# Weight transfers of 4 MB in the FFN, first key halves between the quarters of x

**Profiler page.** How to read it: one execution, slowest core, us unless ns; L and a number is a source line. 1 busy time by engine, 2 the same in 40 slices (tenths; PEclk the granted TensorE clock), 3 DMA queues, 4 the chain that set the end, 5 groups by cost and what they waited for, 6 DMA issues and landing times.

```text
span 803.4 us, 10740 instructions; the slowest of 8 cores (795.8 to 803.4 us)
## 1 busy us (share of the span) xinstructions
PE 612.6 (76%) x4940; PEld 342.0 (43%) x4940; DVE 88.8 (11%) x202; ACT 59.4 (7%) x141; POOL 15.3 (2%) x29
## 2 busy tenths in 40 slices
PE   3999999999999999766566665666666666666564
PEld 2756765576766655332232322332232323222232
DVE  4151131212212201100000000000000000000002
ACT  4040010100001100000100000000000000000001
POOL 3200000000000000000000000000000000000000
PEclk7999999999999999999999999999999999999998
DMA  8999999999999999999999999999999999999993
GB/s 262 342 339 344 334 337 306 322 333 341 347 330 345 334 305 326 342 339 346 325 342 346 343 330 334 338 349 344 321 343 345 348 340 326 344 345 343 332 345 110
DMA packets 37883, 264.44 MB, mean 329 GB/s; under 512 B 4558, under 2 KB 4558, under 8 KB 6607
## 3 DMA queue, kind: packets, MB, share of 16 engines
q1 hardware_dynamic: 35973, 258.51, 95.2%
q0 software_dynamic: 1344, 4.01, 1.5%
q10 hardware_dynamic: 522, 1.25, 0.5%
HBM read 262.40 MB, written 1.34 MB: 328 GB/s over the span
## 4 chain that ended last, share of the span: by engine, by line
DMA 56%; PE 43%; SPq 0%; issue 0%; DVE 0%; ACT 0%; DVEq 0%
PE banks L973 42%; DMA weights_raw<-in_w_gate_up 31%; DMA weights_raw<-in_w_down 17%; DMA weights_raw<-in_w_out 5%; DMA weights_raw<-in_w_key 2%; PE banks L976 1%; SPq L403 0%; ACT y L636 0%; DVE y L770 0%; ACT y L628 0%; SPq L404 0%; DVE resid L925 0%; ACT rms L490 0%; ACT rms L491 0%; DVE rms L933 0%
## 5 line engine op out<-in xcount | busy, mean ns | idle before, releaser
L973 PE MATMUL banks<-weights_raw,area 128*40 128x256 f32 x2368 | 288.2, 386 | 167.7 <-DMA weights_raw<-in_w_gate_up 100.7
L973 PEld LDWEIGHTS banks<-weights_raw,area 128*40 128x40 f32 x2368 | 134.5, 117 | 316.9 <-DMA weights_raw<-in_w_gate_up 141.3
L973 PE MATMUL banks<-weights_raw,x_in 128*40 128x256 f32 (+2 forms) x1024 | 131.1, 425 | 0.9 <-DVE y L770 0.9
L973 PE MATMUL banks<-x_in,weights_raw 128*128 128x264 f32 x384 | 92.9, 402 | 11.5 <-DMA weights_raw<-in_w_key 11.5
L973 PEld LDWEIGHTS banks<-x_in,weights_raw 128*128 128x128 f32 x384 | 75.0, 198 | 28.5 <-DMA weights_raw<-in_w_key 12.2
L973 PEld LDWEIGHTS banks<-weights_raw,x_in 128*40 128x40 f32 (+2 forms) x1024 | 55.4, 115 | 43.0 <-issue 10.8
L875 DVE SCALAR_TENSOR_TENSOR y<-banks,rms,y 104x256 f32<-104x256 f32 x11 | 5.3, 484 | 377.2 <-PE banks L973 377.2
L973 PE MATMUL banks<-weights_raw,y 128*32 128x128 f32 (+2 forms) x416 | 30.0, 317 | 0.0
L973 PEld LDWEIGHTS banks<-weights_raw,y 128*32 128x32 f32 (+1 forms) x416 | 16.5, 112 | 19.4 <-issue 15.4
L605 ACT ACTIVATE y<-banks,rms 104x256 f32<-104x256 f32 x11 | 5.2, 476 | 206.9 <-PE banks L973 206.9
L973 PE MATMUL banks<-weights_raw,fox_in 128*40 128x256 f32 x128 | 14.8, 381 | 2.6 <-DMA weights_raw<-in_w_pb 2.6
(11 more groups left out here) (217 smaller groups left out, 205.5 us busy)
## 6 DMA issues: line engine op xcount, KB each, us to landing
weights_raw<-in_w_gate_up SPq DMA_DIRECT2D x88, 1024.0 KB, 22.8
weights_raw<-in_w_down SPq DMA_DIRECT2D x44, 1024.0 KB, 22.9
weights_raw<-in_w_gates SPq DMA_DIRECT2D x32, 1024.0 KB, 14.2
weights_raw<-in_w_fox SPq DMA_DIRECT2D x24, 1024.0 KB, 16.2
weights_raw<-in_w_gla SPq DMA_DIRECT2D x16, 1024.0 KB, 17.2
weights_raw<-in_w_out SPq DMA_DIRECT2D x16, 1024.0 KB, 22.4
weights_raw<-in_w_pa SPq DMA_DIRECT2D x8, 1024.0 KB, 14.7
weights_raw<-in_w_pb SPq DMA_DIRECT2D x8, 1024.0 KB, 11.1
```

The source lines that it names most:

```text
L973: return pe.matmul(out, lhsT, rhs, start=start, stop=stop, skip_group_check=True)
```

**Old kernel.**

| | before |
|---|---|
| time, median of 3 runs | 810.4 us (808.69 to 862.44) |
| the profiled execution's own time | 805.38 us |
| its span, slowest core | 803.4 us (cores 795.8 to 803.4) |
| TensorE busy | 612.6 us (76%) |
| VectorE, ScalarE, GpSimd busy | 88.8, 59.4, 15.3 us |
| moved by DMA | 264.44 MB, mean 329 GB/s |
| chain that ended last | DMA 56%, TensorE 43% |

**Computes.**

```python
z = rmsnorm(x, g_attn) @ w_in                      # D_MODEL 2048
gq, gk, gv, gr, ga1, fq, fk, fv, ff, gate_a, gate_b = jnp.split(z, offs, axis=-1)
o_gla = gla_chunked(gq, gk, gv, log_a, s0)         # 4 heads, gated linear attention
o_fox = fox_prompt(fq, fk, fv, lf)                 # 8 heads (samples: with a paged past)
o_gla = o_gla * lax.rsqrt(jnp.mean(o_gla * o_gla, axis=-1, keepdims=True) + EPS)
o_gla = (o_gla * g_gla_norm) * jax.nn.silu(gr)
merged = jax.nn.sigmoid(gate_a) * (o_gla @ w_pa) + jax.nn.sigmoid(gate_b) * (o_fox @ w_pb)
x = x + merged @ w_o
h = rmsnorm(x, g_ffn)
x = x + (jax.nn.silu(h @ w_gate) * (h @ w_up)) @ w_down    # D_FF 5632
y = rmsnorm(x, g_final)
```

**Modification.** The first four units come as single transfers of 512 KB, each behind a quarter of x; they are the first halves of keys 0 and 1, then their second halves. Then come the narrow weights and the rules (from SyncE's queue, not ScalarE's), pairs as before, and from the first FFN unit on transfers of eight units (4 MB, 32 KB in each partition), each issued when the eight units in its half of the ring are consumed; the last eight units come as four, two and two. All weights lie in two streams in memory, `w_turn` (those that differ between cores) and `w_all`, in the order of use. The residual's tokens are loaded later, by GpSimd. The sums over x move from unit 0/1 to 3/4, four warm-up products are added, and one product of 64 rows becomes two of 32.

```diff
-WARM = 5
+WARM = 9
...
-    units = [("key", n, i) for n in range(2) for i in range(2)]
+    units = [("key", n, i) for i in range(2) for n in range(2)]
...
+AT_FFN = PLAN.index(("block", J_FFN, 0))
+SINGLES = 4
+
+def by_turn(unit):
+    kind, n, _ = unit
+    return kind == "gv" or kind == "key" and n < GH or kind == "block" and (n == J_GQ or J_R <= n < J_GATE_A or J_PA <= n < J_PB)
+
+def transfers():
+    out = [(u, 1) for u in range(SINGLES)]
+    u = SINGLES
+    while u < UNITS:
+        n = 8 if AT_FFN <= u < UNITS - 8 else 4 if AT_FFN <= u < UNITS - 4 else 2
+        out.append((u, n))
+        u += n
+    return out
+
+TRANSFERS = transfers()
+ARRIVAL = {u: (first % RAW, sum(f % RAW == first % RAW and f <= first for f, _ in TRANSFERS)) for first, n in TRANSFERS for u in range(first, first + n)}
+PLACE = {first: sum(by_turn(v) == by_turn(PLAN[first]) for v in PLAN[:first]) for first, _ in TRANSFERS}
...
-AT_NARROW = 0
-AT_SUM = 1
-AT_JOIN = 3
+AT_NARROW = 3
+AT_SUM = 4
+AT_JOIN = AT_SUM + 3
...
+    def source(u, n):
+        at = P * WIDTH * PLACE[u]
+        return (w_turn if by_turn(PLAN[u]) else w_all)[at:at + P * WIDTH * n].rearrange("(p c) -> p c", p=P)
...
-            def load(u):
+            def load(u, n):
                 if u >= RAW:
-                    sp.wait_ge(on["units_done"], u - RAW + 2)
-                sp.dma_start(raw[:, u % RAW:u % RAW + 2, :].rearrange("p a b -> p (a b)"), source(u)).then_inc(landed[u % RAW // 2], 16)
-
-            for c in range(4):
-                sp.dma_start(x_raw[:, 4 * c:4 * c + 4, :], xT[:, 4 * c:4 * c + 4, :]).then_inc(on[f"x_landed_{c}"], 16)
+                    sp.wait_ge(on["units_done"], u - RAW + n)
+                s = u % RAW
+                sp.dma_start(raw[:, s:s + n, :].rearrange("p a b -> p (a b)"), source(u, n)).then_inc(landed[s], 16)
+
+            for u, n in TRANSFERS[:SINGLES]:
+                sp.dma_start(x_raw[:, 4 * u:4 * u + 4, :], xT[:, 4 * u:4 * u + 4, :]).then_inc(on[f"x_landed_{u}"], 16)
+                load(u, n)
             sp.dma_start(narrow_w, w_narrow).then_inc(on["narrow_landed"], 16)
-            for u in range(0, UNITS, 2):
-                load(u)
+            sp.dma_start(rules[:, :], rules_in).then_inc(on["rules_landed"], 16)
+            for u, n in TRANSFERS[SINGLES:]:
+                load(u, n)
...
             pool.dma_start(state_p, state_end[:, :]).then_inc(on["state_prompt_stored"], 16)
+            pool.dma_start(resid[:, :, :], x_tokens).then_inc(on["resid_landed"], 16)
...
-                if c == 2:
-                    act.dma_start(rules[:, :], rules_in).then_inc(on["rules_landed"], 16)
-                    act.dma_start(resid[:, :, :], x_tokens).then_inc(on["resid_landed"], 16)
...
-                    if u == KEY_END[n] + 1:
+                    if u == max(KEY_END[n] + 1, AT_SUM + 1):
...
-                pe.wait_ge(landed[u % RAW // 2], 16 * (u // RAW + 1))
+                slot, times = ARRIVAL[u]
+                pe.wait_ge(landed[slot], 16 * times)
...
-                            done = add(psum[HALF * m:HALF * m + ZDK, MORE, 0:DV], y[:, 2 * i + m, GH * OWN:MIX], weights(BLOCK * m, DV),
-                                       start=first, stop=last)
+                            for e in range(2):
+                                of = GH * OWN + 32 * e
+                                done = add(psum[strip(2 * m + e), MORE, 0:DV], y[:, 2 * i + m, of:of + 32], weights(BLOCK * m, DV),
+                                           start=first, stop=last)
```

More of the change, by code:

```diff
@@ L57 @@
 RAW = 16
-PAIRS = RAW // 2
 HALF = P // 2
@@ L220, in hybrid_step @@
 def hybrid_step(nc, xT, x_tokens, page_rows, row_in_page, cache_kT, cache_v, cache_lf, state_gla, g_final, gains_in, rules_in, a2_in, w_narrow,
[L221 to L246, removed]
+                w_turn, w_all, y_out, kT, v_prompt, v_sample, lfT, state_s, state_p):
+    def source(u, n):
+        at = P * WIDTH * PLACE[u]
+        return (w_turn if by_turn(PLAN[u]) else w_all)[at:at + P * WIDTH * n].rearrange("(p c) -> p c", p=P)
     with ExitStack() as ctx:
@@ L389, in hybrid_step @@
         on = {name: ctx.enter_context(nc.semaphore(name)) for name in SIGNALS}
-        landed = [ctx.enter_context(nc.semaphore(f"weights_landed_{s}")) for s in range(PAIRS)]
+        landed = [ctx.enter_context(nc.semaphore(f"weights_landed_{s}")) for s in range(RAW)]
         block = ctx.enter_context(nc.Block())
@@ L1294, in _blocks, with _stream @@
     return [w[:, c:c + BLOCK][:, order].reshape(n, 2, P, BLOCK).transpose(0, 2, 1, 3).reshape(n, P, WIDTH) for c in columns]
[L1297 to L1301, removed]
+def _stream(units, turn):
+    return np.concatenate([np.stack([units[PLAN[u][:2]][PLAN[u][2]] for u in range(first, first + n)], axis=1).reshape(-1)
+                           for first, n in TRANSFERS if by_turn(PLAN[first]) == turn])
 def _by_halves(x):
@@ L1365, in _lay_out @@
         "w_narrow": narrow.reshape(KT, P, 32).transpose(1, 0, 2),
[L1366 to L1371, removed]
-    }
-    shared = {n: np.ascontiguousarray(_paired(n, v)) for n, v in shared.items()}
+    }
+    everywhere = {}
+    for h in range(FH):
+        everywhere["key", GH + h] = _tiles(w_in, [FK + DH * h])[0]
+    for g in range(GROUPS):
+        everywhere["fv", g] = _blocks(w_in, [FV + BLOCK * g], False)[0]
+        everywhere["block", J_FQ + g] = _blocks(w_in, [FQ + BLOCK * g])[0]
+    for b in range(NBLOCK):
+        everywhere["block", J_GATE_A + b], everywhere["block", J_GATE_B + b] = _blocks(w_in, [GATE_A + BLOCK * b, GATE_B + BLOCK * b])
+        everywhere["block", J_PB + b], = _blocks(a["w_pb"][0], [BLOCK * b])
+        everywhere["block", J_OUT + b], = _blocks(a["w_o"][0], [BLOCK * b])
+    for b in range(FB):
+        everywhere["block", J_FFN + 2 * b], everywhere["block", J_FFN + 2 * b + 1] = gate[b], up[b]
+        everywhere["down", b] = down[b].reshape(8, P, WIDTH)
+    shared = {n: np.ascontiguousarray(v) for n, v in shared.items()}
+    shared["w_all"] = _stream(everywhere, False)
     turns = []
@@ L1394, in _lay_out @@
             "a2": join([a["w_gla_a2"][0][:, thin], a["b_gla_a"][:, thin]]),
[L1395 to L1398, removed]
-        })
-        turns[-1] = {n: np.ascontiguousarray(_paired(n, v)) for n, v in turns[-1].items()}
+        })
+        if core % 2 == 0:
+            of_heads = {("gv", c): _blocks(w_in[:, GV + wide], [BLOCK * c], False)[0] for c in range(2)}
+            of_heads.update({("block", J_R + c): _blocks(w_in[:, GR + wide], [BLOCK * c])[0] for c in range(2)})
+            of_heads.update({("block", J_PA + b): w for b, w in enumerate(_blocks(a["w_pa"][0][wide, :], whole))})
+        of_core = {("key", h): w for h, w in enumerate(_tiles(w_in[:, GK + thin], [DK * h for h in range(GH)]))}
+        of_core["block", J_GQ] = _blocks(w_in[:, GQ + thin], [0])[0]
+        turns[-1] = {n: np.ascontiguousarray(v) for n, v in turns[-1].items()}
+        turns[-1]["w_turn"] = _stream({**of_heads, **of_core}, True)
     maps, positions = [], []
@@ L1421 @@
 ORDER = ("xT", "x_tokens", "page_rows", "row_in_page", "cache_kT", "cache_v", "cache_lf", "state_gla", "g_final", "gains", "rules", "a2", "w_narrow",
-         "w_key", "w_gq", "w_gla", "w_fox", "w_gates", "w_pa", "w_pb", "w_out", "w_gate_up", "w_down")
+         "w_turn", "w_all")
 RESULTS = {"y": (PAIR, NBLOCK, WIDE), "kT": (P, FH, MINE), "v_prompt": (OWN, FH * DH), "v_sample": (NT, FH * DH), "lfT": (FH, MINE),
```

**After the run.** Slower: a run takes 1.8% more time than it did.

The changed kernel took 822.1 and 823.28 us where the kernel before took 808.55 to 810.4 us on the same chip: a ratio of 1.0177, 95% interval 1.0146 to 1.0209, or some 14 us slower. (Two of its four executions, and one of the four of before, ran with one die at a lower clock and are left out of the ratio; they are why the median over all four reads 847.78 us.)

What follows compares the result with a forecast made beforehand. The prediction took TensorE as the limit from 20 to about 330 us and the weight stream from about 340 us; 810 less 3 us for the early start and 2 us for longer rows gave 805 us, range 793 to 820.

Steps and rivals of the forecast that it cites:

- within 2%: Whole kernel: the outcome that its time stays within 2% of the kernel before, chance 0.72.
- the stream should stay fed: FFN: a half ring is free 4.6 us before the other has landed, against 4.1 us from issue to landing.
- The rival that was named: FFN: idle TensorE drops to 0.50 clock, bursts near 15 us, 1 us lost at 33 transfers, about 840 us; slower chance 0.13.
- Early key halves: Start: first halves of two keys run before x is complete; 4 us counted, perhaps 3 passed on.
- the half clock forecast: Start, 10 to 20 us: the first halves of two keys would run at a clock of 0.50.
- slack from 100 us on: TensorE's stage: the DMA has only 2 to 4% of slack, so perhaps 3 of 4 us are passed on.
- Longer rows: FFN: same bytes in longer rows may give up to 1%, 4 us; 2 us counted.

**Why the prediction was wrong.**

805 us, at most 820, were forecast; the changed kernel took 822 to 823 us, 14 us more than the kernel before (ratio 1.0177). That this is still "within 2%", the outcome given most of the chances, is the width of that band: the direction was missed, and the mechanism that decided it had no term in the sum.

**The step that failed: "the stream should stay fed".** It set 4.6 us of lead (12.3 us for 4 MB less 7.7 us for eight units) against the 4.1 us from issue to landing of a small transfer. The 7.7 us hold at full clock only. The change itself makes TensorE wait for eight units, and behind such a wait it mostly starts at half clock: 16 products took 3.64 us at a granted clock of 0.50 instead of 1.93, and a burst of eight units 8.68 us on the mean instead of 7.7. Half of all requests thus came less than 4 us ahead of the end of the running half; those under 2 us ahead were followed by a landing after 14.25 us, those over 4 us ahead after 12.33 us. The 4.1 us were too small a measure as well: with products of ones behind each burst the clock stayed up (0.95 instead of 0.84 on the slowest core), bursts took 7.61 us and every request came over 3 us ahead, and still some 5 us were lost on the mean of the cores and some 12 us on the slowest.

**The main cause, as shown.** The slots (buffers) of the FFN's ring were given back too late: only after a whole burst, and the burst itself only after the whole half had landed. The DMA engines idled 2 to 4% of the FFN, and the median core moved 327 GB/s instead of 340, which is 16 us. With pairs of units (1 MB) in the FFN and all else as changed the ratio to the kernel before was 0.9997. Cutting the 4 MB into 1 MB pieces while keeping both late steps left the loss (ratio 1.0256). Taking away either late step closed the gaps: with slots returned in pairs and the bursts kept, at half clock as long as in the changed kernel, the DMA share was 1.00 and the ratio 1.0071, of which most was a rate of 333 GB/s at that share instead of 336 (why is open) and the rest TensorE's backlog at the end; with units consumed as they landed and halves returned whole, 1.0014. And a ring of four quarters, 2 MB each, gave 0.9982 with mean clocks of 0.80 to 0.91: it is the lead of the request that counts, not the size of the transfer and not the clock by itself.

**The rival that was named came true, milder.** The forecast named the clock falling in the idle time, bursts stretching, the next transfer asked for late, and 1 us lost at each transfer for 840 us. Bursts rose to 8.68 us, and it was 0.5 us at each (12.82 us from landing to landing against 12.33). The sum held nothing for it, although half clock behind 11.46 us without products stood in the profile of before.

The Trainium skill, on the page "TensorE: Matmul & The Clock Gate", section "HAM oscillation — how this bites in real kernels", describes groups of products that each start cold because the wait for the next transfer between them is too long. The trace agrees on the clock (16 products in 3.64 us at 0.50, against 1.93 us at 1.00); in this kernel the price was paid not by TensorE but through the late request.

**Early key halves: 3 us forecast, none measured.** TensorE did start earlier (9.04 us instead of 17.22 us for the first key product) and at full clock, not at the half clock forecast. But the weights were already coming at full rate, so it reached later units before they had landed: from 20 to 100 us TensorE, with pairs in the FFN, idled 7 us at a DMA share of 1.00. The forecast looked for slack from 100 us on, where it read 327 and 333 GB/s as 2 to 4% (the shares of 0.99 and 0.98 say 1 to 2%); from 20 to 100 us the kernel before already had a share of 1.00 at 340 GB/s, so nothing could be brought forward there. With all of the change but the FFN's transfers the ratio was 0.9997; no run has the early start alone.

**Longer rows: 2 us forecast, none seen.** No row stood behind this term. While the engines were busy, the changed kernel's rate was no higher than before, rather 1% lower (327 GB/s at a share of 0.97 is 337, against 340 at 1.00); so some 4 of the 16 us lie in that rate and not in idle engines. It is no matter of the rows: in 1 MB pieces, with both late steps kept, the slowest core had 315 GB/s at 0.95, which is 332, against 336 with pairs on the same chip. What lowers it is open. The Trainium skill, "DMA: Bandwidth & Descriptors", section "Bandwidth", lists 341 GB/s for 1 MB and 425 GB/s for 16 MB, measured on one core with its neighbour idle. Here, with eight cores streaming and transfers queued, 1 MB (336 to 341 GB/s with pairs, on two chips) and 2 MB (338 to 339 GB/s, on a third) run alike.

**What to carry to other kernels.**

With a ring, count the lead: from the moment a slot can be asked for again to the moment the queue has nothing else left, with the consumer at the clock that it will really have after its wait. Here about 4 us were needed, and two halves of 4 MB left less in half of the cases; four quarters of 2 MB left enough at no cost. The larger transfer brought no rate here and delayed both its landing and its return, and with the DMA engines already fully busy an earlier start of the consumer went into waiting.

**What was not expected of the hardware.**

A request 2 to 3 us ahead of the end of the running 4 MB still cost 1.3 us (13.59 against 12.33), so here a queue with one transfer left was not a fed queue. Whether that time is the start of a transfer or the DMA engines finishing their shares of the running one unevenly is open: no run separates the two.

The clock also fell with short idle times. In the kernel with quarters, TensorE idled mostly 1 to 3 us between bursts of four units, which took 3.65 us at full clock, and on the four cores that were granted only the two levels the mean clock from 400 to 780 us was 0.90 or 0.91; in the kernel before, with idle times of mostly 0.7 to 2.2 us between pairs of 1.93 us, it was 0.99 and 1.00 on its two such cores. The other cores of both kernels show a granted clock of 0.81 over whole stretches: with quarters from 440 to 470 us on core 0, in the kernel before from 386 to 398 us on core 3, where a pair took 2.31 us. No run shows what brings it on; it must not be taken for the half clock behind idle time.
